# Splitting GpSimd's row products into four pieces, and rearranging the last row and root of a two-block kernel

### What does this kernel compute?

```python
def block(args):                       # xb: 128 positions, eb: their 8 x 16 expert indices, gb: their gates
    xb, eb, gb = args
    a = jnp.einsum('nd,nhkd->nhk', xb, jnp.take(u_tab, eb, axis=0))
    w = (gb * jax.nn.gelu(a.astype(jnp.float32))).astype(xb.dtype)
    return jnp.einsum('nhk,nhkd->nd', w, jnp.take(v_tab, eb, axis=0))
...
x_lat = x_lat + m_lat[5] * peer_ffn(hf, peer_wq[l], peer_keys[l], peer_u[l], peer_v[l])
...
return rmsnorm_2(x_lat, norm_final)    # x * rsqrt(mean(x * x) + eps) * norm_final
```

### What was edited?

Three things. GpSimd's product of a row is done in four quarters of 512 columns, one behind each of four successive gathers, the first one seven gathers behind the row. Behind the last row: the last row is no longer accumulated whole by `second_table`, but in two halves in `last`, each followed by its scaling; GpSimd adds the first half to `X` and VectorE the second. ScalarE runs a square root of a spare value ahead of the last two squares.

```diff
-POOL_SHARE, POOL_UNTIL, POOL_BEHIND = 6, 118, 8
+POOL_SHARE, POOL_UNTIL, POOL_BEHIND, POOL_PIECES = 6, 118, 7, 4
...
-            def multiply(q):
-                pool.wait_ge(*row_landed(q))
-                pool.wait_ge(sem("xn2_ready"), 1)
-                pool.tensor_tensor(row(q), row(q), XN2[:, 0, :], ALU.mult).then_inc(sem("pool_made"), 1)
+            def multiply(q, piece):
+                w = slice(piece * CW, (piece + 1) * CW)
+                if piece == 0:
+                    pool.wait_ge(*row_landed(q))
+                    pool.wait_ge(sem("xn2_ready"), 1)
+                ins = pool.tensor_tensor(row(q)[:, w], row(q)[:, w], XN2[:, 0, w], ALU.mult)
+                if piece == POOL_PIECES - 1:
+                    ins.then_inc(sem("pool_made"), 1)
...
-                    if q >= POOL_BEHIND and by_pool(q - POOL_BEHIND):
-                        multiply(q - POOL_BEHIND)
+                    for piece in range(POOL_PIECES):
+                        made = q - POOL_BEHIND - piece
+                        if made >= 0 and by_pool(made):
+                            multiply(made, piece)
...
+            pool.wait_ge(sem("pool_made"), POOL_MADE + 2)
+            pool.wait_ge(acc_free_dve, Q_WQ + OUT_TILES + 4)
+            pool.tensor_tensor(X[:, NB - 1, 0:D // 2], X[:, NB - 1, 0:D // 2], gated_v[:, 0, 0:D // 2], ALU.add).then_inc(
+                sem("pool_made"), 1)
...
-            act.wait_ge(sem("pool_made"), POOL_MADE + 2)
+            act.activation(spare[:, :], l_ms[0][:, 0:1], ACT.Sqrt)
             for j in range(2):
                 w = slice(j * D // 2, (j + 1) * D // 2)
-                act.wait_ge(acc_free_dve, Q_WQ + OUT_TILES + 4 + j)
+                if j == 0:
+                    act.wait_ge(sem("pool_made"), POOL_MADE + 3)
+                else:
+                    act.wait_ge(acc_free_dve, Q_WQ + OUT_TILES + 6)
                 act.activation(gated_v[:, 1, w], X[:, NB - 1, w], ACT.Square,
...
-                for s in range(SLOTS):
+                for s in range(SLOTS if b < NB - 1 else SLOTS - 1):
...
             def last():
-                b = NB - 1
+                b, q = NB - 1, 2 * NB * SLOTS - 1
+                halves = [slice(j * D // 2, (j + 1) * D // 2) for j in range(2)]
+                dve.wait_ge(sem("row_used"), consumed(q) - 1)
+                landed(q)
+                for w in halves:
+                    link(dve.scalar_tensor_tensor(v_ps[:, w], row(q)[:, w], gate_w[:, b, SLOTS - 1:SLOTS], v_ps[:, w], ALU.mult,
+                                                  ALU.add))
+                    link(dve.tensor_tensor(gated_v[:, 0, w], v_ps[:, w], gb2[:, w], ALU.mult))
+                    dve.sem_inc(acc_free_dve, 1)
                 dve.wait_ge(sem("pool_made"), POOL_MADE + 2)
-                halves = [slice(j * D // 2, (j + 1) * D // 2) for j in range(2)]
-                for w in halves:
-                    link(dve.tensor_tensor(gated_v[:, 0, w], v_ps[:, w], gb2[:, w], ALU.mult))
-                    link(dve.tensor_tensor(X[:, b, w], X[:, b, w], gated_v[:, 0, w], ALU.add))
-                    dve.sem_inc(acc_free_dve, 1)
+                link(dve.tensor_tensor(X[:, b, halves[1]], X[:, b, halves[1]], gated_v[:, 0, halves[1]], ALU.add))
+                dve.sem_inc(acc_free_dve, 1)
```

More of the change, by code:

```diff
@@ L2738, in second_table @@
                     pass
-                dve.wait_ge(sem("row_used"), sum(user(p) == "vector" for p in range(2 * (b + 1) * SLOTS)))
                 if b == NB - 1:
                     return
+                dve.wait_ge(sem("row_used"), sum(user(p) == "vector" for p in range(2 * (b + 1) * SLOTS)))
                 dve.wait_ge(split_used, NCH + (b + 1) * (SLOTS // SHARE))
@@ L2777, in last @@
                 dve.wait_ge(sem("rinv_ready"), 7)
+                dve.wait_ge(sem("pool_made"), POOL_MADE + 3)
                 dve.scalar_tensor_tensor(X[:, b, halves[0]], X[:, b, halves[0]], rinv[:, b:b + 1], nfin[:, halves[0]], ALU.mult,
```

### What did one profiled run look like?

The page is one execution under the profiler, slowest core; times in us unless marked ns, Lnnn a source line. Parts: engine busy times, 40 slices in busy tenths (PEclk is TensorE's granted clock), DMA queues, the critical chain, the costliest instruction groups (busy, mean ns, idle before and its releaser), DMA issues.

```text
span 3032.9 us, 24673 instructions
## 1 busy us (share of the span) xinstructions
PE 2102.1 (69%) x8538; PEld 1577.9 (52%) x8538; DVE 2464.2 (81%) x2634; ACT 888.0 (29%) x931; POOL 653.5 (22%) x656
## 2 busy tenths in 40 slices
PE   9999999999999999999999900004555200016552
PEld 7888888888888888788788800001222000002221
DVE  6675689999999987576566899979997899987677
ACT  5544443333334465535455311110000000000001
POOL 0000000000000000000000166773333343333332
PEclk9999999999999999999999955556777555557876
DMA  6454778888888964444354699999999999999997
GB/s 243 172 206 167 292 264 326 325 338 336 333 340 331 346 245 167 145 154 163 125 210 170 224 418 396 418 422 421 422 422 421 422 422 422 422 422 422 422 421 309
DMA packets 133192, 958.53 MB, mean 316 GB/s; under 512 B 14833, under 2 KB 15153, under 8 KB 17137
## 3 DMA queue, kind: packets, MB, share of 16 engines
q0 software_dynamic: 89824, 650.98, 52.7%
q1 hardware_dynamic: 43136, 305.91, 27.4%
q10 hardware_dynamic: 146, 0.53, 0.0%
HBM read 955.23 MB, written 2.13 MB: 316 GB/s over the span
## 4 chain that ended last, share of the span: by engine, by line
PE 57%; DMA 24%; DVE 13%; issue 3%; POOL 2%; ACT 1%; SPq 0%; POOLq 0%; DVEq 0%; ACTq 0%
DMA rows_g<-in_v_tab_dram,idx 18%; PE bank L653 17%; PE bank L657 17%; PE bank L654 17%; DVE rows_g L2686 9%; DMA rows_g<-in_u_tab_dram,idx 5%; PE bank L1195 3%; POOL rows_g L627 2%; PE bank L687 1%; DVE bank L2735 1%; PE bank L1010 0%; PE bank L955 0%; DMA raw<-in_wstream_dram 0%; PE bank L695 0%; DVE WL L1819 0%
## 5 line engine op out<-in xcount | busy, mean ns | idle before, releaser
L1819 DVE TENSOR_TENSOR WL<-raw,WH 128x2048 fp32r<-128x2048 f32 x287 | 657.2, 2291 | 294.4 <-ACT WH L1209 288.9
L1195 PE MATMUL bank<-rows_g,diag 128*128 128x512 f32 x488 | 354.3, 893 | 733.1 <-DMA rows_g<-in_v_tab_dram,idx 733.1
L653 PE MATMUL bank<-WH,UH 128*128 128x512 f32 x1952 | 771.0, 395 | 3.3 <-DVE WL L1819 2.9
L657 PE MATMUL bank<-WH,UL 128*128 128x512 f32 x1952 | 761.2, 390 | 0.0
L654 PE MATMUL bank<-WL,UH 128*128 128x512 f32 x1952 | 760.9, 390 | 0.0
L1209 ACT ACTIVATE WH<-raw 128x2048 fp32r<-128x2048 f32 x287 | 550.2, 1918 | 676.2 <-DMA raw<-in_wstream_dram 659.9
L1195 PEld LDWEIGHTS bank<-rows_g,diag 128*128 128x128 f32 x488 | 135.5, 291 | 952.6 <-issue 653.5
L2686 DVE CUSTOM_DVE_ANT_0 rows_g<-rows_g,bank 128x2048 f32<-128x2048 f32 x233 | 524.5, 2286 | 36.0 <-DMA rows_g<-in_u_tab_dram,idx 35.4
L2735 DVE SCALAR_TENSOR_TENSOR bank<-rows_g,gate_w,bank 128x2048 f32<-128x2048 f32 x193 | 454.6, 2355 | 116.1 <-DMA rows_g<-in_v_tab_dram,idx 98.3
L653 PEld LDWEIGHTS bank<-WH,UH 128*128 128x128 f32 x1952 | 367.2, 188 | 79.9 <-issue 2.8
L657 PEld LDWEIGHTS bank<-WH,UL 128*128 128x128 f32 x1952 | 367.1, 188 | 77.4
(11 more groups left out here) (414 smaller groups left out, 1608.7 us busy)
## 6 DMA issues: line engine op xcount, KB each, us to landing
raw<-in_wstream_dram SPq DMA_DIRECT2D x288, 1024.0 KB, 4.9
ada_w<-in_ada_dram POOLq DMA_DIRECT2D x96, 1024.0 KB, 7.2
rows_g<-in_u_tab_dram,idx POOLq DMA_INDIRECT x256, 23.1
rows_g<-in_v_tab_dram,idx POOLq DMA_INDIRECT x256, 30.5
X<-in_x_dram SPq DMA_DIRECT2D x4, 512.0 KB, 9.5
c_row<-in_c_rows_dram POOLq DMA_DIRECT2D x1, 2048.0 KB, 8.7
ctx_x<-in_ctx_dram POOLq DMA_DIRECT2D x1, 2048.0 KB, 10.5
gb<-mod_rows POOLq DMA_DIRECT2D x2, 1024.0 KB, 5.8
```

The source lines that it names most:

```text
L653: pe.matmul(o, ah[:, k0 + k, t], wh[:, w], start=first and k == 0, stop=False)
L657: mm = pe.matmul(o, al[:, k0 + k, t], wh[:, w], start=False, stop=last and k == nk - 1)
L1195: mm = pe.matmul(bank[c], diag[:, n % 2, :], row(q)[:, c * CW:(c + 1) * CW], start=s == mine[0], stop=s == mine[-1])
L1819: dve.tensor_tensor(WL[:, n % SLOTS_W, :], raw[:, n % SLOTS_W, :], WH[:, n % SLOTS_W, :].bitcast(F32), ALU.subtract).then_inc(lo_ready, 1)
```

### How long did it take before?

| what | value |
|---|---|
| time, median of three (lowest, highest) | 3034.07 us (3032.74, 3034.8) |
| the profiled execution's own time | 3034.68 us |
| its span in the profile | 3032.9 us |
| VectorE busy | 2464.2 us (81%) |
| TensorE busy | 2102.1 us (69%) |
| GpSimd busy | 653.5 us (22%) |
| ScalarE busy | 888.0 us (29%) |
| gathers of `u_tab` and `v_tab` | 256 and 256, from issue to landing 23.1 and 30.5 us (median) |

### Did it help?

The kernel needs nearly the same time, 0.2% less.

The changed kernel takes 3028.40 us (median of 19 runs, 3024.99 to 3032.22), the kernel before 3034.07 us (19 runs, 3030.39 to 3038.41): 5.7 us less, a ratio of 0.998 with a 95% interval of 0.9974 to 0.9986. Single runs of either kernel scatter by 7 to 8 us, so what follows compares stretches inside the traces and uses medians only for the sums.

A forecast was written before the change was run, and what follows sets the result against it. Gathers filling the DMA engines bound the kernel from about 1760 us to the last landing, then the path behind the last row; 4.4 plus 1.9 us, 6.3 in all, takes 3034.1 to 3027.8 us, range 3024.8 to 3032.0.

The forecast's parts named there:

- That time comes off only at the DMA shortfall or behind the last row: From about 1760 us to the last landing, gathers fill the DMA engines except between 1850 and 1900 us, losing about 4.7 us.
- That the shortfall comes from VectorE's time: Between 1850 and 1900 us VectorE is busy for 49.5 of 50 us, so buffers come free too late.
- That the five small operations of VectorE that GpSimd's products held for some 15 us in all would each be held for about a microsecond at most: Between 1750 and 1880 us, quarter products of about 1.1 us with gathers between hold such an operation about a microsecond.
- That 4.4 us of the DMA engines' loss of 4.7 would come back: Between 1850 and 1900 us, VectorE falls less far behind, so 4.4 us of the DMA loss returns.
- That 1.9 us would be saved behind the last row: Behind the last row: one addition of 1.24 us less about 0.2, plus 0.9 from the table load, together 1.9 us.
- the 0.9 us forecast: Behind the last row: the 1.28 us table load goes ahead of the squares; about 0.4 already overlaps, saving 0.9 us.
- the 0.2 us allowed for the extra instruction: Behind the last row: about 0.2 us taken off the 1.24 us gained by having X's second half earlier.
- That GpSimd, which now waits for a row one gather earlier, might leave the DMA queue short at seven products from 1943 to 2037 us: Rival: each product leaves the queue short by 1.25 us, costing 8.7 us, time about 3036.5 us; no separate chance given.
- The sum: Whole kernel: 4.4 us from the DMA loss and 1.9 behind the last row make 6.3 us, giving 3027.8 us.

### Why was the prediction right, and where its sizes were off?

The main cause of the measured gain: in the kernel before, VectorE lost 16.6 us held under GpSimd's whole products, fell behind, and released row buffers too late, so that the DMA engines ran short of gathers between 1850 and 1900 us (381 GB/s, where they moved 421 with no shortfall). With the pieces and gathers between them it lost 8.6 us, and the shortfall was gone: 1290.8 instead of 1294.6 us from the first gather to the last landing, about two thirds of the 5.7 us. The rearranged end, behind the last row, gave the other third, 1.7 us: from the last landing to the end of the last scaling 10.1 us instead of 11.8.

- **That time comes off only at the DMA shortfall or behind the last row:** right. With only GpSimd's products changed the kernel took 4.5 us less than before and kept the 11.8 us behind the last landing; with only the end changed it took 2.4 us less (interval from 0 to 5.5 us), kept the shortfall, and had 10.1 us behind the last landing.
- **That the shortfall comes from VectorE's time:** right, and it does not come from GpSimd being kept from the gathers. With 9.2 us of idle reductions added on VectorE to the changed kernel, the stretch from the first gather to the last landing grew from 1290.8 to 1295.7 us; with 8.0 us of dots taken from VectorE in the kernel before, products whole, it fell from 1294.6 to 1290.6 us.
- **That the five small operations of VectorE that GpSimd's products held for some 15 us in all would each be held for about a microsecond at most:** this is the step that was off. Seven operations were held, by 1.0 to 1.8 us each, so that the waits were halved, from 16.6 to 8.6 us. A piece took 1.28 us where 1.1 had been estimated from a quarter of the whole, and operations that used to run just after a whole product now meet the next piece. It did no harm, because half was enough: the rate stayed at 419 GB/s or more in each 10 us from 1763 to 1973 us, so there was nothing left to win there. That half would be enough was not worked out ahead, and in that the forecast had some luck.
- **That 4.4 us of the DMA engines' loss of 4.7 would come back:** measured 3.8 us between the two traces, and 4.6 us between the kernel with only the end changed (1295.36 us) and the one with both changes (1290.81 us). The term was right within the scatter of the loss itself.
- **That 1.9 us would be saved behind the last row:** measured 1.7. The square root run ahead, which moves the table load off the chain, gave the 0.9 us forecast. The halves gave 0.8 instead of 1.0: two half accumulations take 1.30 us each where the whole one took 2.37, which is the 0.2 us allowed for the extra instruction, and the gaps between the operations of the chain grew by another 0.2 us.
- **That GpSimd, which now waits for a row one gather earlier, might leave the DMA queue short at seven products from 1943 to 2037 us:** it did not; from 1945 to 2035 us the DMA engines moved 422 GB/s, against 421 before. (In the trace of the kernel before, these seven products run from 1940 to 2034 us.)
- **The sum:** 6.3 us forecast, 5.7 measured; 3027.8 us forecast, 3028.4 measured. That is 0.19% faster (interval 0.14% to 0.26%), just short of the 0.2% that had been given a chance of one half.

The Trainium skill, SBUF — State Buffer, "Who interferes with whom", says that VectorE and GpSimd share one pair of ports as an exclusive lock: casts and tensor_scalar can contend for it, in their two-port modes; operations with two SBUF inputs contend with a GpSimd instruction that reads SBUF; any other operation with at most one SBUF input does not. This case agrees: in the kernel before, a cast of 0.19 us and a TENSOR_SCALAR of 0.18 us took 3.2 us and ended with the product, and a SCALAR_TENSOR_TENSOR with both inputs in SBUF took 4.5 us. Dots that read one operand from PSUM kept their 2.28 us beside products (none between 1740 and 1960 us took over 2.29), and so did idle reductions from PSUM, 2.29 us beside a piece.

The Trainium skill, ScalarE: Activation LUTs, "What ACT_TABLE_LOAD costs", gives about 1283 ns for the load itself. The trace agrees with that (1.28 us), and only the 0.9 us of it that nothing else covered came off the chain.

### What carries over to other kernels?

Where the DMA engines are nearly full, look for the stretch in which they are not, and ask which engine releases the buffers late; the time that this engine loses elsewhere, here to short operations held under another engine's long ones, is worth only as much as the shortfall, and removing half of it can be enough. Test such a cause in both directions: give the engine the lost time back as idle work, and take the same time from its other work. Splitting a long product that holds a partner need not make it harmless: here the partner got in only where a gather was issued between the pieces.

### What did the runs show of the hardware that was not expected?

- Four GpSimd products of 512 columns, one right behind the other, held a cast of VectorE of 0.19 us for 3.66 us, through the ends of the second and the third, until the fourth ended; with a gather issued behind each piece the same cast took 1.20 us. The gather itself did not let it in: the cast was done by 1841.10 us, with the end of its piece, and the gather is recorded from 1841.20. Behind a piece that a gather follows GpSimd's records leave 0.16 us free, and between pieces one right behind the other they leave none; whether that is the reason is open. The changed kernel's timeline:

```profile
1839.77 1.27 POOL L614 TENSOR_TENSOR rows_g<-rows_g,XN 128x512 f32<-128x512 f32 x1
...
1839.90 1.20 DVE L2650 CAST top_f<-top_i 128x64 f32<-128x64 uint32 x1
...
1841.20 1.35 POOL L631 DMA_INDIRECT rows_g<-in_u_tab_dram,idx  x1 [0.16 <-issue]
```

- A cast that came up while GpSimd issued a gather was held too, through the rest of the gather and the whole next piece: 1.99 us instead of 0.18, the longest wait in the changed kernel.

```profile
1753.33 0.97 POOL L631 DMA_INDIRECT rows_g<-in_u_tab_dram,idx  x1 [0.16 <-issue]
...
1753.65 1.99 DVE L2675 CAST idx<-pick_f 128x32 uint32<-128x32 f32 x1
1754.32 1.28 POOL L614 TENSOR_TENSOR rows_g<-rows_g,XN 128x512 f32<-128x512 f32 x1
```

- In the changed kernel a TENSOR_TENSOR of VectorE is recorded as starting 0.13 us before a GpSimd piece (1809.36 and 1809.49 us) and was still held, 1.95 us instead of 0.69, to 0.55 us behind the piece. Held operations of 0.18 us end only 0.05 us behind the recorded end of their piece, so the hold seems to end about 0.13 us ahead of that record; if it also begins as much ahead of it, the piece came first. The order of the two is not settled by this.
